# Hybrid attention layer on eight cores: a tile's projection moved from the prologue into the first stage, and longer lags in three elementwise chains

### What is the reference?

```python
def hybrid_layer(x, ...):
    h = rms_norm(x, g_pre)
    proj = h @ w_in                                                      # (B, S, 5648)
    qa, ka, va, za, qb, kb, vb, zb, lr, gate_a, gate_b = jnp.split(proj, idx, axis=-1)
    ...
    oa = diff_attention(qa, ka, va, lam, slopes)       # two causal softmax maps with ALiBi, p0 - lam * p1
    oa = rms_norm(oa, g_sub_a) * (1.0 - lam_init)
    ya = (oa.reshape(B, S, A_V) * jax.nn.silu(za)) @ w_up_a
    glog = jax.nn.log_sigmoid((lr @ w_alpha + b_alpha).astype(f32)) / GLA_TAU
    ...
    ob = gla_chunked(qb, kb, vb, glog).astype(x.dtype) # gated linear attention: a state carried along the rows
    ob = rms_norm(ob, g_sub_b)
    yb = (ob.reshape(B, S, B_V) * jax.nn.silu(zb)) @ w_up_b
    y = jax.nn.sigmoid(gate_a) * ya + jax.nn.sigmoid(gate_b) * yb
    return x + rms_norm(y @ w_out, g_post)
```

### Which lines change?

The prologue projects q, k and v for tile 0 alone, merged with tile 1's norm and transposes; tile 1's projection goes into stage 0, merged with tile 0's GLA chunks, and the six weight pieces are loaded once more for it. In the unit list of the norm (`a_units`), two statistics and two norms stand ahead of the first transpose. The decay of a GLA chunk's keys is multiplied out on GpSimd into one array, so that four VectorE operations per column half become one. The transpose of the last GLA chunk goes into the next stage, behind the first gate chains. The posts of a head are split and spaced over nine places in place of six, and the squares go to buffers of the same chain in place of `junk`. In the last stage, which has no projection, the GLA units weigh four times as much in the interleaving.

```diff
--- before.py
+++ after.py
@@ -449,7 +449,7 @@
         SEQ_E0 = ["GA0", "GB0"]
         SEQ_E = ["U0"] + [f"{n}{p_}" for p_ in range(1, 4) for n in ("GA", "GB", "U")] + [f"WO{i}" for i in range(4)]
         SEQ_G = ["VB0", "VB1", "ZB0", "ZB1", "QB0", "QB1"]
-        wseq = QKV + SEQ_Z + SEQ_G
+        wseq = QKV + SEQ_Z + SEQ_G + (QKV if ntiles > 1 else [])
         for t in range(1, ntiles):
             wseq = wseq + SEQ_E0 + SEQ_Z + SEQ_E + SEQ_G + (QKV if t + 1 < ntiles else [])
         wseq = wseq + SEQ_E0 + SEQ_E
@@ -653,6 +653,11 @@
                 for c in range(2):
                     dve(lambda e, c=c: e.tensor_copy(out=eblast[:, c, :], in_=eb[c].rearrange("p (s j) -> p s j", j=128)[:, :, 127]),
                         [f"s{4 + c}"], ["eblast"])
+                for c in range(2):
+                    pool(lambda e, c=c: e.tensor_tensor(out=gl[c].rearrange("p (s j) -> p s j", j=128),
+                                                        in0=cum[c].rearrange("p (s j) -> p s j", j=128),
+                                                        in1=eblast[:, c, :].unsqueeze(2).to_broadcast([128, 4, 128]), op=ALU.mult),
+                         [f"s{2 + c}", "eblast"], [f"s{c}"])
 
             def ev_vb(t_, s, b):
                 dve(lambda e: e.tensor_copy(out=vb[:, s, :], in_=BANK[b][:, :]), [b], [f"vb{s}"])
@@ -671,12 +676,8 @@
                 else:
                     dve(lambda e: e.tensor_tensor(out=ktT[:, c, :], in0=BANK[b][:, :], in1=cum[c], op=ALU.mult),
                         [b, f"s{2 + c}"], [f"ktT{c}"])
-                    for s in range(4):
-                        sl = slice(s * 128, (s + 1) * 128)
-                        dve(lambda e, s=s, sl=sl: e.scalar_tensor_tensor(out=khT[:, c, sl], in0=BANK[b][:, sl],
-                                                                         scalar=eblast[:, c, s:s + 1], in1=cum[c][:, sl],
-                                                                         op0=ALU.mult, op1=ALU.mult),
-                            [b, f"s{2 + c}", "eblast"], [f"yT{4 + c}"])
+                    dve(lambda e: e.tensor_tensor(out=khT[:, c, :], in0=BANK[b][:, :], in1=gl[c], op=ALU.mult),
+                        [b, f"s{c}"], [f"yT{4 + c}"])
 
             qku = fm_chunk(t, SEQ_G[4:6], ev_qk)
             return u_lr, alpha, soft, decay, vbu, zbu, qku
@@ -726,9 +727,9 @@
             o = gl[s % 2]
             for hd in range(4):
                 i = s * 4 + hd
-                dve(lambda e, hd=hd, i=i: e.scalar_tensor_tensor(out=junk[:, 0:128], in0=o[:, hd * 128:(hd + 1) * 128], scalar=1.0,
+                dve(lambda e, hd=hd, i=i: e.scalar_tensor_tensor(out=ATs[:, hd, :], in0=o[:, hd * 128:(hd + 1) * 128], scalar=1.0,
                                                                  in1=o[:, hd * 128:(hd + 1) * 128], op0=ALU.mult, op1=ALU.mult,
-                                                                 accum_out=ssb[:, i:i + 1]), [f"s{s % 2}"], ["junk", f"ssb{s}"])
+                                                                 accum_out=ssb[:, i:i + 1]), [f"s{s % 2}"], ["ATs", f"ssb{s}"])
             sl = slice(s * 4, (s + 1) * 4)
             dve(lambda e: e.tensor_scalar(out=rsb[:, sl], in0=ssb[:, sl], scalar1=1.0 / 128, scalar2=EPS, op0=ALU.mult, op1=ALU.add),
                 [f"ssb{s}"], [f"rsb{s}"])
@@ -893,33 +894,32 @@
         def w(c, fn, *args):
             return (c, lambda: fn(*args), False)
 
+        def a_units(t):
+            st = [z(a_stat, t, s) for s in range(4)]
+            nm = [z(a_norm, t, s) for s in range(4)]
+            tr = [w(0.6, a_tr, t, s) for s in range(4)]
+            none = (0.0, lambda: None, False)
+            return [st[0], st[1], nm[0], nm[1], none, tr[0], st[2], tr[1], st[3], nm[2], nm[3], none, tr[2], tr[3]]
+
         def stage_units(t):
             units = u_za(t)
             if t >= 1:
                 head, body = u_e(t - 1)
-                units = head + before(units, drain_posts) + body + u_f(t - 1)
+                units = head[0:4] + [w(0.4, g_tr, 3)] + head[4:] + before(units, drain_posts) + body + u_f(t - 1)
             u_lr, alpha, soft, decay, vbu, zbu, qku = u_glaproj(t)
-            units = units + u_lr
-            nxt = t >= 1 and t + 1 < ntiles
             mid = [w(0.26, alpha(0)), w(0.26, alpha(1)), z(soft), z(decay)]
-            gproj = vbu[0:2] + mid[0:1] + vbu[2:4] + mid[1:3] + vbu[4:6] + mid[3:4] + vbu[6:] + zbu
-            a_side = []
-            if nxt:
-                for s in range(4):
-                    if s >= 2:
-                        a_side.append(w(0.6, a_tr, t + 1, s - 2))
-                    a_side.append(z(a_stat, t + 1, s))
-                    if s >= 1:
-                        a_side.append(z(a_norm, t + 1, s - 1))
-                a_side += [z(a_norm, t + 1, 3), w(0.6, a_tr, t + 1, 2), w(0.6, a_tr, t + 1, 3)]
-            units = units + merge(gproj + qku, a_side)
-            core = [w(0.6, g_khat)]
+            gproj = u_lr + vbu[0:2] + mid[0:1] + vbu[2:4] + mid[1:3] + vbu[4:6] + mid[3:4] + vbu[6:] + zbu + qku
+            nxt = t + 1 < ntiles
+            if nxt and t >= 1:
+                gproj = merge(gproj, a_units(t + 1))
+            units = units + gproj
+            k = 1.0 if nxt else 4.0
+            core = [w(0.6 * k, g_khat)]
             for s in range(4):
-                core += [w(0.3, g_at, s), w(0.6, g_o, s), w(0.3, g_s, s), z(g_ew, s)]
+                core += [w(0.3 * k, g_at, s), w(0.6 * k, g_o, s), w(0.3 * k, g_s, s), z(g_ew, s)]
                 if s >= 1:
-                    core += [w(0.4, g_tr, s - 1)]
+                    core += [w(0.4 * k, g_tr, s - 1)]
                 core += [z(g_ew2, s)]
-            core += [w(0.4, g_tr, 3)]
             if nxt:
                 units = units + merge(u_qkv(t + 1), core)
             else:
@@ -966,6 +966,8 @@
 
         def evac(stage):
             bank = stage - 1
+            while any(f.__name__ == "p1" for f in posts):
+                run_post()
             n = 3 if bank < 2 else 2
             i0 = 3 * bank
             src = poa[bank][:, 0:n * 130].rearrange("p (i c) -> p i c", c=130)
@@ -985,18 +987,20 @@
                 dve(lambda e: e.tensor_tensor(out=oaf[:], in0=v4[:, :, 0, :], in1=v4[:, :, 1, :], op=ALU.add),
                     ["tmpo0", "tmpo1", "tmpo2"], ["oaf"])
 
-            def p2():
-                for a in range(4):
-                    dve(lambda e, a=a: e.scalar_tensor_tensor(out=junk[:, 0:128], in0=oaf[:, a, :], scalar=1.0, in1=oaf[:, a, :],
+            def p2(lo, hi):
+                for a in range(lo, hi):
+                    dve(lambda e, a=a: e.scalar_tensor_tensor(out=gtA[gi][:, a, :], in0=oaf[:, a, :], scalar=1.0, in1=oaf[:, a, :],
                                                               op0=ALU.mult, op1=ALU.mult, accum_out=ssa[:, h * 4 + a:h * 4 + a + 1]),
-                        ["oaf"], ["junk", f"ssa{h}"])
+                        ["oaf"], [f"gtA{gi}", f"ssa{h}"])
+                if hi < 4:
+                    return
                 dve(lambda e: e.tensor_scalar(out=rsa[:, c4], in0=ssa[:, c4], scalar1=1.0 / 128, scalar2=EPS, op0=ALU.mult, op1=ALU.add),
                     [f"ssa{h}"], [f"rsa{h}"])
                 pool(lambda e: e.tensor_tensor(out=rstda[:, c4], in0=rsa[:, c4], in1=lams[:, 5:6].to_broadcast([128, 4]), op=ALU.pow),
                      [f"rsa{h}", "nhalf"], [f"rstda{h}"])
 
-            def p3():
-                for a in range(4):
+            def p3(lo, hi):
+                for a in range(lo, hi):
                     dve(lambda e, a=a: e.scalar_tensor_tensor(out=gtA[gi][:, a, :], in0=oaf[:, a, :],
                                                               scalar=rstda[:, h * 4 + a:h * 4 + a + 1],
                                                               in1=szA[:, a, h * 128:(h + 1) * 128], op0=ALU.mult, op1=ALU.mult),
@@ -1011,7 +1015,10 @@
                 dve(lambda e: e.tensor_copy(out=gaT[t % 2][:, h, :].rearrange("p (a q) -> p a q", a=4), in_=v[:, 0:4, :]),
                     [b], [f"gaT{t % 2}_{h}"])
 
-            posts.extend([p1, p2, lambda: None, p3, lambda: None, p4])
+            def none():
+                pass
+
+            posts.extend([p1, lambda: p2(0, 2), lambda: p2(2, 4), none, lambda: p3(0, 2), lambda: p3(2, 4), none, none, p4])
 
         def run_units(units):
             for _, f, _ in units:
@@ -1022,40 +1029,12 @@
         xst["limit"] = 8
         x_load()
         xst["limit"] = len(xseq)
-        for s in range(4):
-            a_stat(0, s)
-            a_norm(0, s)
-            a_tr(0, s)
+        run_units(a_units(0))
         setup_small()
-        pst = {}
-
-        def pro_fm(t, nm, ev):
-            res = []
-            for i in range(2):
-                for jj in range(2):
-                    res += fm_chain(t, lambda i=i: pst[f"{nm}{i}"], jj, lambda b, i=i, jj=jj: ev(t, 2 * i + jj, b))
-            return res
-
-        emit_load()
```

(25 more changed lines are left out.)

### Where does the old version spend its time?

How to read it: one execution, slowest core, us unless ns; L and a number is a source line. 1 busy time by engine, 2 the same in 40 slices (tenths; PEclk the granted TensorE clock), 3 DMA queues, 4 the chain that set the end, 5 groups by cost and what they waited for, 6 DMA issues and landing times.

```text
span 1796.3 us, 27798 instructions; the slowest of 8 cores (1782.6 to 1796.3 us)
## 1 busy us (share of the span) xinstructions
PE 1492.4 (83%) x10323; PEld 751.0 (42%) x10512; DVE 892.6 (50%) x2340; ACT 865.6 (48%) x1714; POOL 154.0 (9%) x231
## 2 busy tenths in 40 slices
PE   2775587779978898789987899888998889998877
PEld 1333233334434443444444444444454445444433
DVE  3467556564556345563446434364334561334464
ACT  3251345314452445335563455744667547667512
POOL 1011111010101001010000000000001010000011
PEclk9896799999999998999999999999999999999979
DMA  9674387413351325313252122521224311214113
GB/s 266 192 222 139 95 274 213 134 58 112 126 185 49 102 85 179 103 58 96 96 177 80 60 95 95 165 83 60 74 86 170 95 48 59 71 51 150 48 58 106
DMA packets 76368, 207.26 MB, mean 115 GB/s; under 512 B 9024, under 2 KB 27728, under 8 KB 76240
## 3 DMA queue, kind: packets, MB, share of 16 engines
q1 hardware_dynamic: 65376, 172.03, 31.6%
q0 software_dynamic: 8928, 32.51, 4.6%
q10 hardware_dynamic: 1936, 0.94, 0.2%
HBM read 172.94 MB, written 32.51 MB: 114 GB/s over the span
## 4 chain that ended last, share of the span: by engine, by line
PE 62%; DVE 23%; ACT 6%; DMA 4%; issue 3%; POOL 2%; ACTq 0%; SPq 0%; POOLq 0%; DVEq 0%
PE ps_f L268 37%; PE ps_q L268 11%; PE ps_oa L268 11%; DMA sb_KT<-w_in 3%; DVE sb_gtA L1000 2%; DVE sb_tmpo L975 2%; DVE sb_gtB L743 2%; DVE sb_junk L729 1%; DVE sb_state L719 1%; DVE sb_yT L676 1%; ACT sb_PT L950 1%; DVE sb_junk L990 1%; DVE sb_scr L646 1%; DVE sb_ATs L699 1%; ACT sb_wring L376 1%
## 5 line engine op out<-in xcount | busy, mean ns | idle before, releaser
L950 ACT ACTIVATE sb_PT<-ps_q 128x512 bf16<-128x512 f32 (+3 forms) x1152 | 580.8, 560 | 622.1 <-PE ps_q L268 621.1
L268 PE MATMUL ps_f<-sb_hT,sb_wring 128*128 128x512 bf16 x1542 | 413.6, 395 | 44.5 <-DVE sb_junk L990 7.4
L268 PE MATMUL ps_oa<-sb_V,sb_PT 128*128 128x129 bf16 x4224 | 347.9, 225 | 3.9 <-DVE sb_tmpo L975 2.9
L268 PEld LDWEIGHTS ps_oa<-sb_V,sb_PT 128*128 128x128 bf16 x4224 | 283.6, 100 | 131.5 <-issue 47.9
L268 PE MATMUL ps_f<-sb_wring,sb_hT 128*128 128x512 bf16 x938 | 248.2, 390 | 21.9 <-DVE sb_vb L658 3.7
L268 PE MATMUL ps_q<-sb_QT,sb_KT 64*128 64x512 bf16 (+3 forms) x1152 | 229.6, 380 | 11.3 <-ACT sb_PT L950 11.2
L268 PEld LDWEIGHTS ps_f<-sb_hT,sb_wring 128*128 128x128 bf16 x1624 | 143.1, 100 | 193.7 <-issue 91.5
L268 PEld LDWEIGHTS ps_q<-sb_QT,sb_KT 64*128 64x128 bf16 x1152 | 58.0, 93 | 200.9 <-issue 182.4
L268 PEld LDWEIGHTS ps_f<-sb_wring,sb_hT 128*128 128x128 bf16 x992 | 86.4, 100 | 108.6 <-issue 45.4
L794 DVE SCALAR_TENSOR_TENSOR sb_scr<-sb_scr,ps_f 128x512 f32<-128x512 f32 x59 | 40.4, 685 | 170.4 <-PE ps_f L268 170.4
L268 PE MATMUL ps_f<-sb_wring,sb_yT 128*128 128x512 bf16 x459 | 118.7, 385 | 2.9 <-issue 0.8
(11 more groups left out here) (129 smaller groups left out, 1510.9 us busy)
## 6 DMA issues: line engine op xcount, KB each, us to landing
sb_wring<-wsc SPq DMA_DIRECT2D x204, 512.0 KB, 3.8
sb_xb<-x SPq DMA_DIRECT2D x60, 512.0 KB, 4.2
sb_KT<-w_in SPq DMA_DIRECT2D x88, 256.0 KB, 8.0
out<-sb_xb POOLq DMA_DIRECT2D x32, 512.0 KB, 3.2
wsc<-sb_wring POOLq DMA_DIRECT2D x30, 512.0 KB, 7.7
sb_KT<-w_out SPq DMA_DIRECT2D x16, 256.0 KB, 8.2
sb_KT<-w_up_a SPq DMA_DIRECT2D x8, 256.0 KB, 8.3
sb_KT<-w_up_b SPq DMA_DIRECT2D x8, 256.0 KB, 8.6
```

Of the source, the lines that this page charges most:

```text
L268: P.op("pe", lambda e: e.matmul(out=out_, lhsT=lhsT, rhs=rhs, start=start, stop=stop, **kw), reads=reads, writes=writes)
L950: act(lambda e, m=m: e.activation(out=PT[pp][:, m, c0:512], in_=BANK[banks[m]][:, c0:512], func=AF.Exp, bias=cbias, scale=1.0), [banks[m]] ...
```

### What were the times without the change?

| | |
|---|---|
| Median of 3 runs | 1799.26 us (1796.78 to 1802.73) |
| Profiled execution, its own time | 1797.91 us |
| Its span on the slowest core | 1796.3 us (cores 1782.6 to 1796.3) |
| TensorE matmul (PE) busy | 1492.4 us, 83% of the span |
| VectorE (DVE) busy | 892.6 us, 50% |
| ScalarE (ACT) busy | 865.6 us, 48% |
| GpSimd (POOL) busy | 154.0 us, 9% |
| Granted TensorE clock, mean of this core | 0.936 |
| Memory traffic | read 172.94 MB, written 32.51 MB, 114 GB/s over the span |

### Faster or slower?

The kernel now needs 4.9% less time.

The changed kernel took 1713.16 us (median of 4 runs, 1710.04 to 1715.85) against 1800.99 us, a ratio of 0.9511 with a 95% interval of 0.9482 to 0.9541: 88 us, or 4.9%, faster. It lies in the predicted range, 11 us under the predicted 1724 us. In some executions, whatever the kernel, the cores of one die had a lower granted clock and the time came out some per cent longer; all times and ratios from here on are of the others.

A forecast was written before the change was run, and what follows sets the result against it. Weights and short chains were taken to bound the start, later TensorE itself, stopped by transposes too close behind VectorE. Gains of 30 + 36 + 9 = 75 us gave 1724 us, range 1685 to 1763 us.

The forecast's parts named there:

- The start: Prologue and stage 0: stage 0 starts 35 us earlier, 5 us are given back, 30 us net gained.
- The 5 us to be given back: From stage 0 on: shared transfers, with six pieces loaded again and next-stage weights fetched later, cost 5 us.
- the idle TensorE of stage 0: Two stretches of stage 0's GLA chunks: 24 us of TensorE idling take in the moved matmuls, so stage 0 grows little.
- The steady stages: Stages between start and last stage: longer lags remove stops on TensorE's path, gaining 36 us.
- three waits that sum to 72 us: TensorE's path in the steady stages: waits of 25.4, 25.1 and 21.2 us that longer lags aim at, half taken as gained.
- the uncovered wait the prediction named: Steady stages: a removed stop partly uncovers the next wait, so only half of 72 us was taken as gained.
- The last stage: Last stage: GLA chunks spread over the attention in place of running late gain about 9 us.
- The strongest way to the other side: Late weights delay stage 1 beyond the prologue's gain, added waits eat the rest: about 1812 us; chance of slower 0.04.

The follow-up runs named there:

- all three lags put back together: The changed kernel with the last GLA chunk's transpose, the norm's unit order in the stages and the head's posts as before: 1754.31 us, ratio 0.9753.

### Why was the prediction right in its sum and wrong in its terms?

The main cause of the 88 us (ratio 0.9511, 0.9482 to 0.9541) is that TensorE stops less for short VectorE chains in the stages after the first. Putting back only the old spacing of a head's posts cost 35 us, putting back the VectorE work on the squares and the decayed keys 26 us, the old weight of the GLA chunks in the last stage 18 us, the last chunk's transpose 13 us. The projection that gives the change its name is worth 4 us, which is not clear of zero. These sum to 96 us, each good to 7 to 9 us. That the predicted sum of 75 us came so close to 88 us is partly luck: the start was put some 22 us too high, the later stages 30 us too low.

**The start: predicted 30 us, measured 4 to 8.** The prediction let stage 0 begin 35 us earlier: 21 us for the moved matmuls, the other 14 us for interleaving the norm chains. This step failed on what paces the prologue. It began 20 us earlier. TensorE's matmul time there fell by 19.5 us (57.0 to 37.5 us, mean of the cores), as the moved matmuls should have it, but its time without a matmul stayed at 41 to 42 us: the interleaving gave nothing that can be seen. The prologue had come down to its transfers: the new one moves 273 GB/s with the transfer engines busy for 95% of its 81 us, and its chain holds four waits for weights, 44 us in sum. The trace before had told this. There the transfer engines were busy for 81% of 100.7 us, so the estimate is 82 us of transfers, and nearly the same bytes still had to move. The prediction itself named the weights as the bound of the start, and yet took off TensorE's time in full. The 5 us to be given back were 12: stage 0 grew by 4.5 and stage 1 by 7.4 us. With only the old prologue put back the kernel took 1714.02 us against 1713.16 us. The step that the idle TensorE of stage 0 would take in the moved matmuls held for the most part: stage 0 has 22 us more of matmul time (57.7 to 79.8 us, mean of the cores) and is 4.5 us longer.

**The steady stages: predicted 36 us, measured 55.** The prediction took half of three waits that sum to 72 us. With all three lags put back together, stages 2 to 6 took 33 us more, so the term fits what it was meant for; but half fits only one of the two waits that were put back alone. The last chunk's transpose, put back, brought 30 us of wait and cost 13 us; in two stages with such a stop of 4.2 us in each the length stayed within 0.2 us, since TensorE otherwise waited a little later for VectorE's attention outputs and ScalarE's exps. That is the uncovered wait the prediction named. The posts' wait, 28 us before and 9 us now over the whole span, was worth 35 us. For the norm's order nothing can be seen beside these two (it was not run alone). The term came out short because a part of the change was left out of the sum: the squares no longer share a buffer with ScalarE's, and the decayed keys take one VectorE operation in place of four. That is worth 26 us, 17.5 us of it in stages 2 to 6, though VectorE's busy time fell by only 16 us in all; which of the two halves counts was not tried.

**The last stage: predicted 9 us, measured 20.** The mechanism was right and mis-sized. The heavier weight, which spreads the last tile's GLA chunks over the attention, gave 18 us by itself, 16 us of it in that stage (243.0 to 227.2 us).

**The clock: not in the prediction.** In stages 2 to 7, 44 of 72 us are TensorE's time without a matmul; 28 us are shorter matmuls, with the granted clock up from 0.96 to 0.99. In the kernel before, the clock fell to its lower level of 1.2 GHz at most stops of some 4 us; here are a stop and what follows it, at a stage's end in the kernel before (stretch and length, busy time of PE, PEld, DVE, ACT and POOL, granted clock, transfer share, GB/s):

```profile
1218.00:1230.10 12.10, 11.70 (x105) 6.72 (x106) 8.28 (x25) 5.23 (x12) 1.65 (x3) 1.00 0.09 23
1230.10:1234.30 4.20, 0.04 (x1) 0.07 (x2) 3.77 (x12) 0.00 (x0) 0.88 (x1) 0.84 0.58 186
1234.30:1241.00 6.70, 6.48 (x29) 2.68 (x31) 3.24 (x14) 3.09 (x6) 0.38 (x1) 0.59 0.00 0
1241.00:1250.00 9.00, 8.55 (x66) 4.26 (x66) 1.83 (x5) 5.80 (x12) 0.63 (x1) 1.00 0.12 45
```

When work resumes, 29 matmuls take 6.7 us at 0.59, and the clock is full again after that. The slowest core of the changed kernel ran at full clock without a break from 776 to 1615 us. What the low clock alone costs was tried in one place. With spare matmuls put into the stop at each stage's end of the old kernel, low clock in stages 2 to 6 fell by 35 us and these stages by 8.4 us; the timed ratio, 0.9973 (0.9940 to 1.0006), includes 1, while the executions in which no core's mean clock was pulled further down (1789.9 us against 1798.2 us) have a ratio of 0.995. The Trainium skill, "TensorE: Matmul & The Clock Gate", section "Terms", puts the penalty of the gate at about the throttled time times one less the granted share. An estimate by that rule would be half of 35 us, 17.5 us; the measured 8.4 us is less, so in this kernel the rule was an upper bound.

**The strongest way to the other side** was that stage 1 would wait for weights that are no longer fetched while the chunks run. Something of it may have come: stage 1 grew by 7.4 us, and with only the old prologue it was 198.3 in place of 204.2 us. But with only the old posts it was 196.2 us, so the growth is not shown to be the weights'.

### What carries over to other kernels?

Before work is moved out of a stretch, read what paces the stretch: its transfers alone set a length below which it will not come while it moves the same bytes (here 82 us of transfers in a stretch of 101 us, which ended at 81 us). Where an engine runs in program order, look for short chains that put a transpose right behind the operation that feeds it, and for scratch buffers shared between engines (not shown here apart from the lighter keys). A wait's length in the list is not its price, since one wait that fell by 19 us was worth 35 us and another of 30 us only 13. Put the parts back one at a time before crediting the one that the change is named after.

### What did the runs show of the hardware?

In the profiled execution with 14 spare matmuls more for each tile, the four cores of one die had a granted clock of 0.81: two of them from 34 to 318 us, most of that time, and the other two from 1666 us to the end, 103 to 216 us a core in all. The kernel before had none of it in its profiled execution, the changed kernel 3.5 to 10.3 us on each core. That the spare matmuls bring it on is not shown: in four of 17 executions of the kernel before on that chip, too, two cores of a die had a mean clock of 0.918 to 0.927, where the other six had 0.93 to 0.94. The Trainium skill, "TensorE: Matmul & The Clock Gate", section "Part 1: The HAM clock gate", names a limit of 13/16 that takes a whole die when three of its cores run dense matmuls. 0.81 is that level, but here it came by pairs of cores, and from 318 to 1666 us it was absent though all eight cores ran the same matmuls, with TensorE busy for 89% of stages 3 to 6.
